# Eight PSUM banks instead of two for the matmul outputs outside attention

## What was changed

All eight banks go into one ring. `mm_next` takes them in turn, except between the first attention tile and the last `b1_pe` of a block, where it takes two as before. Each allocation's view and its dependency name become those of the bank given. The counter runs on; a block makes 96 allocations (32 in the projections, 12 in attention, 4, 8, 32 and 8 behind it).

```diff
-    mmc = [0]
+    BK = [MM[0][:, :], MM[1][:, :]] + [SCB[i][:, :, :].rearrange("p a b -> p (a b)") for i in range(4)] + \
+         [PV[i][:, :, :].rearrange("p a b -> p (a b)") for i in range(2)]
+    BKN = ["mm0", "mm1", "sc0", "sc1", "sc2", "sc3", "pv0", "pv1"]
+    ring = {"n": 8, "c": 0}
     def mm_next():
-        i = mmc[0] % 2
-        mmc[0] += 1
+        i = ring["c"] % ring["n"]
+        ring["c"] += 1
         return i
+
+    def bn(i):
+        return BKN[i]
...
+        ring["n"] = 2
         attn_prologue(0)
         for t in range(NT):
             attn_heads(t, filler=make_filler(t))
...
         if nxt is not None:
             b1_pe(nxt, NT - 1)
+        ring["n"] = 8
         chk(3)
         for kq in range(4):
             bi = mm_next()
-            Y3 = MM[bi][:, :].rearrange("p (c j) -> p c j", j=T)
+            Y3 = BK[bi].rearrange("p (c j) -> p c j", j=T)
...
             for hf in range(2):
                 bi = mm_next()
                 for kt in range(8):
-                    P.pe(lambda e, bi=bi, kt=kt, t=t, hf=hf: e.matmul(MM[bi][:, :], lhsT=mrg[:, kt, t * 128:(t + 1) * 128],
+                    P.pe(lambda e, bi=bi, kt=kt, t=t, hf=hf: e.matmul(BK[bi], lhsT=mrg[:, kt, t * 128:(t + 1) * 128],
                                                                      rhs=Wout[:, kt, hf * 512:(hf + 1) * 512], start=(kt == 0), stop=(kt == 7)),
-                         reads=["mrg", "Wout"], writes=["mm%d" % bi])
-                tt_("dve", xbuf[xi][:, hf * 512:(hf + 1) * 512], MM[bi][:, :], xbuf[xi][:, hf * 512:(hf + 1) * 512], ALU.add,
-                    ["mm%d" % bi, "xbuf%d" % xi], ["xbuf%d" % xi])
+                         reads=["mrg", "Wout"], writes=[bn(bi)])
+                tt_("dve", xbuf[xi][:, hf * 512:(hf + 1) * 512], BK[bi], xbuf[xi][:, hf * 512:(hf + 1) * 512], ALU.add,
+                    [bn(bi), "xbuf%d" % xi], ["xbuf%d" % xi])
```

More of the change, by code:

```diff
@@ L324, in build_program @@
             hh, dd = h0 + k_ // 2, k_ % 2
[L325 to L328, removed]
+            P.pe(lambda e, bi=bi, k_=k_, hh=hh, dd=dd: e.matmul(BK[bi][:, k_ * 128:(k_ + 1) * 128], lhsT=flipf[:], rhs=ebraw[:, hh, dd, :],
+                                                              start=True, stop=True), reads=allraw + ["flipf"], writes=[bn(bi)])
+        P.act(lambda e, bi=bi, h0=h0: e.activation(out=EB[:, h0:h0 + 2, :, :].rearrange("p a b c -> p (a b c)"), in_=BK[bi],
+                                                   func=AF.Exp), reads=[bn(bi)], writes=["EB"])
     P.dve(lambda e: e.memset(EB[64:128, :, 0, 0:64], 0.0), reads=["EB"], writes=["EB"])
@@ L451, in build_program @@
             bi = mm_next()
-            tpv = MM[bi][:, :].bitcast(BF16)[:, 0:T * 128].rearrange("p (s c) -> p s c", c=128)
+            tpv = BK[bi].bitcast(BF16)[:, 0:T * 128].rearrange("p (s c) -> p s c", c=128)
             for s in range(T):
@@ L456, in build_program @@
                     tpv[:, s, :], src[:, k, 4 * kq:4 * kq + 4, :].rearrange("p a b -> p (a b)"), identb[:]),
-                    reads=["BpT%s%d" % ("ri"[reim], k), "identb"], writes=["mm%d" % bi])
+                    reads=["BpT%s%d" % ("ri"[reim], k), "identb"], writes=[bn(bi)])
             P.act(lambda e, tpv=tpv, kq=kq, reim=reim: e.activation(out=Wa[:, kq, :, reim, :], in_=tpv, func=AF.Copy),
-                  reads=["mm%d" % bi], writes=["Wa"])
+                  reads=[bn(bi)], writes=["Wa"])
     if marks is not None:
@@ L481, in build_program @@
             bi = mm_next()
-            ov = MM[bi][:, 0:128]
+            ov = BK[bi][:, 0:128]
             sl = slice(4 * kq, 4 * kq + 4)
@@ L486, in build_program @@
                 rhs=cTrb[:, sl, :].rearrange("p a b -> p (a b)"), start=True, stop=False),
-                reads=["BpTr%d" % tau, "cTrb"], writes=["mm%d" % bi])
+                reads=["BpTr%d" % tau, "cTrb"], writes=[bn(bi)])
             P.pe(lambda e, ov=ov, tau=tau, sl=sl: e.matmul(
@@ L490, in build_program @@
                 rhs=ncTib[:, sl, :].rearrange("p a b -> p (a b)"), start=False, stop=True),
-                reads=["BpTi%d" % tau, "ncTib"], writes=["mm%d" % bi])
+                reads=["BpTi%d" % tau, "ncTib"], writes=[bn(bi)])
             if tau == 0:
-                tt_("dve", kt1[:], ov, maskbd[:], ALU.mult, ["mm%d" % bi, "maskbd"], ["kt1"])
+                tt_("dve", kt1[:], ov, maskbd[:], ALU.mult, [bn(bi), "maskbd"], ["kt1"])
                 P.dve(lambda e, kq=kq: e.scalar_tensor_tensor(out=Kin[:, kq, 0, :], in0=identf[:], scalar=dT[:, kq:kq + 1],
@@ L497, in build_program @@
             else:
-                tt_("dve", Kin[:, kq, tau, :], ov, maskbd[:], ALU.mult, ["mm%d" % bi, "maskbd"], ["Kin"])
+                tt_("dve", Kin[:, kq, tau, :], ov, maskbd[:], ALU.mult, [bn(bi), "maskbd"], ["Kin"])
     P.dve(lambda e: e.memset(Xl[:], 0.0), writes=["Xl"])
@@ L552, in proj_fm @@
         for kt in range(8):
-            P.pe(lambda e, hT=hT, bi=bi, wi_=wi_, kt=kt: e.matmul(MM[bi][:, :], lhsT=WT[wi_][:, kt, :], rhs=hT[:, kt, :],
+            P.pe(lambda e, hT=hT, bi=bi, wi_=wi_, kt=kt: e.matmul(BK[bi], lhsT=WT[wi_][:, kt, :], rhs=hT[:, kt, :],
                                                           start=(kt == 0), stop=(kt == 7)),
-                 reads=["wt%d" % wi_, HT], writes=["mm%d" % bi])
+                 reads=["wt%d" % wi_, HT], writes=[bn(bi)])
         return bi
@@ L601, in b1_pe @@
             bi = mm_next()
-            tpv = MM[bi][:, :].bitcast(BF16).rearrange("p (k c) -> p k c", c=128)
+            tpv = BK[bi].bitcast(BF16).rearrange("p (k c) -> p k c", c=128)
             for kt in range(8):
                 P.pe(lambda e, tpv=tpv, kt=kt, xw=xw: e.transpose(tpv[:, kt, :], xw[:, kt * 128:(kt + 1) * 128], identb[:]),
-                     reads=[xres, "identb"], writes=["mm%d" % bi])
+                     reads=[xres, "identb"], writes=[bn(bi)])
             P.dve(lambda e, tpv=tpv, t=t, hTw=hTw: e.tensor_tensor(out=hTw[:, :, t * 128:(t + 1) * 128], in0=tpv,
                                                                   in1=g1T[:, :].unsqueeze(2).to_broadcast([128, 8, 128]), op=ALU.mult),
-                  reads=["mm%d" % bi, "g1T"], writes=[hres])
+                  reads=[bn(bi), "g1T"], writes=[hres])
         if b == 0:
@@ L620, in build_program @@
             bi = proj_fm(c)
-            P.act(lambda e, bi=bi, c=c: e.activation(out=qT[:, c, :], in_=MM[bi][:, :], func=AF.Copy),
-                  reads=["mm%d" % bi], writes=["qT"])
+            P.act(lambda e, bi=bi, c=c: e.activation(out=qT[:, c, :], in_=BK[bi], func=AF.Copy),
+                  reads=[bn(bi)], writes=["qT"])
         for c in range(4):
             bi = proj_fm(4 + c)
-            P.dve(lambda e, bi=bi, c=c, kofs=kofs: e.tensor_copy(kT[:, c, kofs:kofs + TB], MM[bi][:, :]),
-                  reads=["mm%d" % bi], writes=["kT"])
+            P.dve(lambda e, bi=bi, c=c, kofs=kofs: e.tensor_copy(kT[:, c, kofs:kofs + TB], BK[bi]),
+                  reads=[bn(bi)], writes=["kT"])
         for hf in range(2):
@@ L632, in build_program @@
                 for kt in range(8):
-                    P.pe(lambda e, hT=hT, bi=bi, wi_=wi_, kt=kt, t=t: e.matmul(MM[bi][:, 0:256], lhsT=hT[:, kt, t * 128:(t + 1) * 128],
+                    P.pe(lambda e, hT=hT, bi=bi, wi_=wi_, kt=kt, t=t: e.matmul(BK[bi][:, 0:256], lhsT=hT[:, kt, t * 128:(t + 1) * 128],
                                                                        rhs=W2[wi_][:, kt, :], start=(kt == 0), stop=(kt == 7)),
-                         reads=["w2_%d" % wi_, HT], writes=["mm%d" % bi])
+                         reads=["w2_%d" % wi_, HT], writes=[bn(bi)])
                 P.act(lambda e, bi=bi, gt=gt, hf=hf: e.activation(
-                    out=Vr[:, gt % 8, 4 * hf:4 * hf + 4, 0:64], in_=MM[bi][:, 0:256].rearrange("p (h d) -> p h d", d=64),
-                    func=AF.Copy), reads=["mm%d" % bi], writes=["Vr"])
+                    out=Vr[:, gt % 8, 4 * hf:4 * hf + 4, 0:64], in_=BK[bi][:, 0:256].rearrange("p (h d) -> p h d", d=64),
+                    func=AF.Copy), reads=[bn(bi)], writes=["Vr"])
         for hf in range(2):
@@ L643, in build_program @@
                 for kt in range(8):
-                    P.pe(lambda e, hT=hT, bi=bi, wi_=wi_, kt=kt, t=t: e.matmul(MM[bi][:, 0:256], lhsT=hT[:, kt, t * 128:(t + 1) * 128],
+                    P.pe(lambda e, hT=hT, bi=bi, wi_=wi_, kt=kt, t=t: e.matmul(BK[bi][:, 0:256], lhsT=hT[:, kt, t * 128:(t + 1) * 128],
                                                                        rhs=W2[wi_][:, kt, :], start=(kt == 0), stop=(kt == 7)),
-                         reads=["w2_%d" % wi_, HT], writes=["mm%d" % bi])
-                P.act(lambda e, bi=bi, t=t, hf=hf: e.activation(out=zas[:, t, 256 * hf:256 * hf + 256], in_=MM[bi][:, 0:256],
-                                                                 func=AF.Silu), reads=["mm%d" % bi], writes=["zas"])
+                         reads=["w2_%d" % wi_, HT], writes=[bn(bi)])
```

(74 more changed lines are left out.)

## What the kernel has to compute

```
h = RMSNorm(x)
q,k,v,z_a | u,z_s | g_a,g_s = split(h @ W_in)            # 1024 -> 5120
y_a = (BandAttn(q,k,v) * silu(z_a)) @ W_attn_out         # 8 heads of 64, chunk of 64 + 8 earlier chunks
y_s = (GLU(gelu(S5(u))) * silu(z_s)) @ W_ssm_out         # diagonal complex state space
x   = x + (sigmoid(g_a)*y_a + sigmoid(g_s)*y_s) @ W_out
out = RMSNorm(x)
```

## Baseline

| | before |
|---|---|
| time, median of 3 runs | 2185.64 us (2180.57 to 2190.27) |
| profiled execution: time / span of its slowest core | 2178.39 us / 2176.7 us |
| TensorE matmul busy | 1451.0 us (67%) |
| VectorE busy | 851.9 us (39%) |
| ScalarE busy | 632.1 us (29%) |
| GpSimd busy | 412.5 us (19%) |
| mean granted TensorE clock, share of full | 0.760 to 0.765 on the eight cores |
| chain that ended last, by engine | PE 47%, DVE 17%, issue 10%, ACT 9%, POOL 9%, DMA 6% |

### Its profile

The page is one execution under the profiler, slowest core; times in us unless marked ns, Lnnn a source line. Parts: engine busy times, 40 slices in busy tenths (PEclk is TensorE's granted clock), DMA queues, the critical chain, the costliest instruction groups (busy, mean ns, idle before and its releaser), DMA issues.

```text
span 2176.7 us, 38682 instructions; the slowest of 8 cores (2163.0 to 2176.7 us)
## 1 busy us (share of the span) xinstructions
PE 1451.0 (67%) x11648; PEld 822.6 (38%) x11648; DVE 851.9 (39%) x1909; ACT 632.1 (29%) x1338; POOL 412.5 (19%) x764
## 2 busy tenths in 40 slices
PE   0112865986588855986578855877568865887677
PEld 0110443344343543344433444334433443334432
DVE  0496165223633165222633155222542155222633
ACT  0110242224322342224422342224422243223321
POOL 2210031202211131202211031202311031211311
PEclk9755856996589856996589955997579955997589
DMA  9963410242013300242003400232003400232012
GB/s 106 117 78 70 140 44 1 88 149 75 1 39 127 117 30 1 88 145 78 2 25 121 136 31 2 88 130 94 1 16 108 159 30 1 69 128 77 2 34 103
DMA packets 99259, 155.17 MB, mean 71 GB/s; under 512 B 40944, under 2 KB 46960, under 8 KB 99056
## 3 DMA queue, kind: packets, MB, share of 16 engines
q1 hardware_dynamic: 54128, 120.20, 18.0%
q0 software_dynamic: 40320, 15.73, 7.1%
q10 hardware_dynamic: 4608, 16.78, 1.9%
HBM read 151.63 MB, written 27.26 MB: 82 GB/s over the span
## 4 chain that ended last, share of the span: by engine, by line
PE 47%; DVE 17%; issue 10%; ACT 9%; POOL 9%; DMA 6%; DVEq 1%; ACTq 1%; POOLq 0%; SPq 0%
PE mm L553 20%; POOL PB L686 5%; PE mm L885 4%; DVE yat L728 3%; PE mm L873 3%; PE mm L868 3%; PE mm L644 2%; DMA ebraw<-rel_bias_x 2%; PE sc L667 2%; ACT PB L681 2%; PE mm L830 2%; ACT PB L689 2%; DVE u L346 2%; PE pv L698 2%; PE mm L752 2%
## 5 line engine op out<-in xcount | busy, mean ns | idle before, releaser
L553 PE MATMUL mm<-hT,wt 128*128 128x512 bf16 x2048 | 464.2, 384 | 27.9 <-ACT qT L621 14.8
L553 PEld LDWEIGHTS mm<-hT,wt 128*128 128x128 bf16 x2048 | 196.3, 99 | 290.1 <-issue 72.9
L698 PE MATMUL pv<-Vr,PB 128*128 128x65 bf16 x1200 | 107.2, 237 | 178.3 <-ACT PB L689 174.0
L686 POOL TENSOR_TENSOR PB<-tmpE,EB 128x256 bf16<-128x256 f32 (+1 forms) x256 | 174.9, 684 | 129.7 <-ACT tmpE L684 103.6
L346 DVE TENSOR_TENSOR E<-mm,SG 128x512 f32<-128x512 f32 x128 | 88.5, 692 | 262.3 <-PE mm L868 237.2
L689 ACT ACTIVATE PB<-sc,vecs 128x256 bf16<-128x256 f32 (+1 forms) x240 | 112.9, 471 | 253.0 <-POOL PB L686 253.0
L752 PE MATMUL mm<-uT,Wa 32*128 32x64 bf16 x2048 | 153.0, 235 | 7.8 <-DVE Sh L762 7.8
L698 PEld LDWEIGHTS pv<-Vr,PB 128*128 128x128 bf16 x1200 | 72.2, 120 | 227.2 <-issue 224.0
L885 PE MATMUL mm<-Wout,mrg 128*128 128x512 bf16 x512 | 127.2, 409 | 45.2 <-DVE xbuf L346 26.4
L667 PE MATMUL sc<-qT,kT 64*128 64x128 bf16 x1200 | 138.1, 291 | 21.1 <-ACT PB L681 21.1
L683 POOL MEMSET PB<- 64x64 bf16 x224 | 32.4, 145 | 607.1 <-ACT PB L681 601.2
(11 more groups left out here) (150 smaller groups left out, 1931.8 us busy)
## 6 DMA issues: line engine op xcount, KB each, us to landing
wt<-wsc SPq DMA_DIRECT2D x256, 256.0 KB, 3.1
xbuf<-x SPq DMA_DIRECT2D x64, 512.0 KB, 5.2
w<-wsc SPq DMA_DIRECT2D x32, 512.0 KB, 4.4
out<-xbuf ACTq DMA_DIRECT2D x32, 512.0 KB, 3.2
wsc<-w_in POOLq DMA_DIRECT2D x32, 256.0 KB, 10.7
wsc<-w_in POOLq DMA_DIRECT2D x4, 512.0 KB, 17.9
Wout<-w_out POOLq DMA_DIRECT2D x8, 256.0 KB, 3.6
Wglu<-w_glu POOLq DMA_DIRECT2D x4, 256.0 KB, 3.5
```

What stands on the lines that cost most here:

```text
L553: P.pe(lambda e, hT=hT, bi=bi, wi_=wi_, kt=kt: e.matmul(MM[bi][:, :], lhsT=WT[wi_][:, kt, :], rhs=hT[:, kt, :], start=(kt == 0), stop=(kt ...
L686: P.pool(lambda e, pb=pb, na=na, h=h, te=te: e.tensor_tensor(out=pb[:, 0:na, :], in0=te[:, 0:na, :], in1=EB[:, h, 0:na, :], op=ALU.mult), ...
L698: P.pe(lambda e, pvreg=pvreg, pb=pb, d=d, kt_=kt_, h=h, n_=n_, nd=len(dls): e.matmul(pvreg, lhsT=pb[:, d, :], rhs=Vr[:, kt_ % 8, h, :], st ...
```

## A guess before measuring

Where the change acts, TensorE was taken to alternate between computing and waiting for a bank. Gains of 50 to 55 us at block boundaries, 21 for hT and 6 for uT gave about 80 off 2185.6: 2105 us, range 2078 to 2142.

## On the chip

Change in run time: -5.1%.

| | before | after |
|---|---|---|
| time, median | 2188.17 us (10 runs) | 2073.95 us (9 runs) |
| ratio after / before | | 0.9492, 95% interval 0.946 to 0.9524 |
| profiled execution: time / span of its slowest core | 2178.39 / 2176.7 us | 2076.34 / 2074.8 us |
| TensorE matmul busy | 1451.0 us (67%) | 1399.8 us (67%) |
| VectorE / ScalarE / GpSimd busy | 851.9 / 632.1 / 412.5 us | 852.2 / 631.3 / 412.7 us |

The kernel became 5.1% faster, about 111 us. The ratio goes by the executions in which neither half of the chip ran slower than the other, so it is not quite that of the medians. No engine has less to do, and yet the matmul busy time fell. Of the 51 us in the table some 17 are a gap in the profile: 112 of the 11648 matmul records are missing on the core profiled after.

What follows compares the result with a forecast made beforehand.

Steps and rivals of the forecast that it cites:

- keep their pace: Merge (gates) and attention: no change of pace from eight banks, so no gain counted there.
- 50 to 55 us: Output stage and next q, k projections, up to v: gain taken out of 63 us over seven block boundaries.
- The limit: Output stage into q and v: with the bank waits gone, weights issued from 1186.97 set the pace.
- 10 of its 63 us: Block boundaries: slow matmuls behind the stops, about 1.4 us more per block, beside 52.6 us of waiting.
- the 16.3 forecast: Start of the next block's q, limited by its weights: near 1190 on the timeline before, rather than at 1194.5.
- each stop ended at a lower pace: Output stage and q: 48 matmuls took 12.21 us where 16 undisturbed took 3.61, about 1.4 us more per block.
- 27 us: S5 output: about 3 us a block, 21 in all, from hT's bank, and perhaps 6 of the 15.8 us uT wait.
- The count of allocations: S5 output: the first group's bank becomes a score bank, so eight L821 matmuls (2.7 us) move under VectorE's recurrence.
- The way to slower: Projections: one longer stop for streamed weights, then lower clock; ten us more per block, ending near 2200 us; slower 0.02.
- the sum of 80 us: Whole kernel: gains at the block boundaries and S5 output, about 80 us off 2185.6; chance of faster 0.93.

Runs made afterwards that it cites:

- The three parts alone: Kernel before, eight banks in one part only, two elsewhere: S5 output, ratio 0.9831; GLU and gates, 0.9839; output stage through next projections, 0.9808.

## Afterwards

### Why the prediction was too cautious

The direction and the kind of cause were right: matmul groups waited for the reader of a bank used two allocations before, and eight banks take those waits away. This is the main cause of the measured 5.1%. When all eight banks were used but the waits of two kept, the time was that of before (ratio 0.9996, 0.9975 to 1.0018). The forecast was 80 us, to 2105 us and no lower than 2078; measured were 111 us, to 2074.

**The step that failed** was that merge and attention "keep their pace", that is, a gain of nothing. For attention it held: 90.8 us a block before and after. For the merge (the gates stage), and for the GLU, which the forecast did not name, it failed: the list of waits names hardly a wait for a bank there and TensorE looked busy, yet it stopped. With eight banks for the GLU and the gates alone the kernel took 0.9839 of the time before (0.9776 to 0.9901), about 35 us. In the gates, behind each group of four matmuls (0.86 us) the next needs the bank of two groups before, and that bank's reader, a ScalarE sigmoid or a VectorE multiply of 0.69 us, starts only when its own group has ended; so the next group started 0.98 to 1.09 us behind the last and not 0.86. The profile gives a matmul group the same length either way, and the stop of 0.1 to 0.2 us is hidden in it. Also put at nothing were v, z_a and u, 0.9 to 1.7 us a block, 7 to 14 us in eight blocks; there it was a wait that the list of waits names, 7.2 us of z_a's matmuls for ScalarE, and no hidden stop.

**The output stage and q were mis-sized the other way.** 50 to 55 us were forecast up to v; the stages gave 2.8 + 2.3 us a block, 36 us in seven boundaries. The limit had been named, weights that stand in the queue, but they were taken to be issued as early as before, 13.2 us behind the first output matmul, and to land some 3 us later. In the slowest boundary they were issued at 15.1 us, because a store of the output, for which the x load ahead of them waits, took 4.5 us to land and not 2.7. Then they took 5.2 us (issued 1144.14, first matmul 1149.32, DMA share 0.96 meanwhile). TensorE was idle for 4.75 us, and its granted clock was 0.67 for 5.1 us behind that, so the pace that the forecast wanted back (10 of its 63 us) was not gained there. In three of the seven boundaries q did start at 15.0 to 15.1 us, ahead of the 16.3 forecast. With the four weight loads issued ahead of the x load, which waits for a store, the kernel fell a further 35 us, to 2038.8. One reading of the rows was wrong without harm to the sum: not each stop ended at a lower pace. Behind the stops of 1.53 to 1.77 us for the adds 16 matmuls took 3.61 us at a granted clock of 1.00; of these stops, only behind ScalarE's stop of 2.15 us was it 0.56, for 3.87 us.

**The S5 output was right in its mechanism and somewhat small in size**: 27 us were forecast (21 for the bank of hT and 6 for that of uT). The traces show 4.2 us a block on the slowest cores and 5.2 by the median, 34 to 41 us, and with eight banks for this part alone the kernel gained about 37 us (ratio 0.9831, 0.9768 to 0.9894). The wait of 55.9 us for hT became one of 35.3 us for the state itself, 20.6 less, as forecast. The wait for uT went whole, 15.8 us, while the GLU's wait for uT grew by 5.4. The count of allocations, by which the first group lands in a score bank, held.

**The way to slower did not come.** It was that TensorE runs ahead, stops once and longer for weights, and goes on at the lower clock. It did so, but the stops cost 24.8 us in all, only part of what the stage gained. (Ten us more a block, as that way had it, would add 70 to 80 us to the forecast of 2105 and end near 2180, not at 2200.)

The three parts alone add up to 5.2%, the whole gave 5.1%, so no part is seen to hide another. That the sum of 80 us came as near as it did is in part luck: the output stage and q, some 16 us too large, covered about a third of what was put at nothing or too small.

### What to carry to other kernels

Where a matmul group is about as long as the reading of its bank (here 0.86 us against 0.69 us), two accumulation banks cost a short stop behind it; a third bank removed that here in the GLU and the gates, and the longer waits too but in the stage whose reader is held up by other work (three banks gave 4.1 of the 5.1%). Look for such stops in the distance between group starts and in idle weight loads, since the matmul's own busy share counts them as work. And before an engine is let run ahead, follow what it will need next through its queue: here a weight load stood behind a load that waited for a store, and issuing it earlier was worth 1.6%.

### What was not expected of the hardware

- Groups of four matmuls of 512 columns have a length of 1.02 to 1.03 us in the profile and follow each other at 0.86 us when nothing stops them, at granted clock 1.00 in both cases. TensorE was "busy" 43.7 of 46.6 us in the gates before (94%) and 41.6 of 43.95 us after (95%, on a core with all records), nearly the same share, with 2.65 us less.
- Four 256 KB weight loads issued together behind a 512 KB load and beside a 512 KB store let the first matmul start 5.2 us after their issue; over the whole run the median from issue to landing was 3.2 us. The first of these four loads landed after 3.2 to 5.5 us in the seven blocks.
